# One of four scaled one-hots built by VectorE, and two splits put later in the first gate build

### Which function is being tuned?

```python
i1 = jnp.take_along_axis(top_i[:, :, 0], best_j // PEER_TOPK, axis=-1)
i2 = jnp.take_along_axis(top_i[:, :, 1], best_j % PEER_TOPK, axis=-1)
expert = i1 * PEER_KEYS + i2
g = jax.nn.softmax(best_s, axis=-1)
u = jnp.take(u_tab, expert, axis=0)
act = jax.nn.gelu(jnp.einsum('thkd,td->thk', u, xc).astype(jnp.float32), approximate=False) * g
vv = jnp.take(v_tab, expert, axis=0)
return jnp.einsum('thk,thkd->td', act.astype(vv.dtype), vv)
```

### Which lines change?

VectorE makes only three `hot2` a step, ScalarE scales three, and VectorE writes the fourth scaled one-hot straight into `hot2g` with one tensor_scalar (compare, then multiply), announced by a semaphore of its own that TensorE also waits for. The split of the first table tile and of the tokens moves from after step 3 to after step 47 on both engines. The gate steps inside the dense loop stay as they were.

```diff
--- before.py
+++ after.py
@@ -246,6 +246,7 @@
         shifted, exped, sel_ready, sel_turned, sel_copied, expert_ready = (
             sem("shifted"), sem("exped"), sem("sel_ready"), sem("sel_turned"), sem("sel_copied"), sem("expert_ready"))
         hot1_ready, hot2_ready, hot2g_ready = sem("hot1_ready"), sem("hot2_ready"), sem("hot2g_ready")
+        last_ready = sem("last_ready")
         g_done, g_copied = sem("g_done"), sem("g_copied")
         gates_early = sem("gates_early")
         gates_stored = [sem("gates_stored0"), sem("gates_stored1")]
@@ -839,6 +840,8 @@
                 pe.wait_ge(sel_copied, taken)
                 pe.wait_ge(hot1_ready, s + 1)
                 pe.wait_ge(hot2g_ready, s + 1)
+                if taken == 1:
+                    pe.wait_ge(last_ready, s + 1)
                 after(pe, g_copied, s - 1)
                 j = t % 2
                 for x in range(4):
@@ -1171,11 +1174,11 @@
                 h = (h_a, h_b)[n]
                 copy(whole(h[:, 0]), whole(h_raw[n])).then_inc(h_hi_ready, 1)
 
-            def scale_hot(s, col, t):
+            def scale_hot(s, col, t, tokens=4):
 
                 act.wait_ge(hot2_ready, s + 1)
                 after(act, g_done, s - 1)
-                for x in range(4):
+                for x in range(tokens):
                     last = A(hot2g[:, t % 2, x, :], hot2[:, t % 2, x, :], ACT.Copy, scale=sel_t[:, 2, bass.ds(col + x, 1)])
                 last.then_inc(hot2g_ready, 1)
 
@@ -1231,7 +1234,7 @@
 
             def early_step(i, Q, t, opens):
 
-                scale_hot(4 * i + t, 16 * i + 4 * t, t)
+                scale_hot(4 * i + t, 16 * i + 4 * t, t, tokens=3)
                 if not opens:
                     copy_gates(4 * i + (t - 1), Q % 2, 16 * i + (4 * t - 4 - 64 * Q), t + 3)
                     return
@@ -1243,12 +1246,12 @@
             for Q in range(4):
                 for t in range(4):
                     early_step(4 * Q, Q, t, t == 0)
-                if Q == 0:
-                    split_u(0, 0, 0, 0)
-                    split_h(0)
                 with act.Fori(4 * Q + 1, 4 * Q + 4) as i:
                     for t in range(4):
                         early_step(i, Q, t, False)
+                if Q == 2:
+                    split_u(0, 0, 0, 0)
+                    split_h(0)
             copy_gates(FIRST_STEPS - 1, 1, 60, 3)
             flush(3)
 
@@ -1682,6 +1685,19 @@
                 tt(hot1[:, j], each(sel_t[:, 0, :], col), iota.unsqueeze(1).broadcast_to(four),
                    ALU.is_equal).then_inc(hot1_ready, 1)
 
+            def first_keys(s, col, t):
+
+                j = t % 2
+                dve.wait_ge(sel_copied, 1)
+                after(dve, hot2g_ready, s - 1)
+                tt(hot2[:, j, 0:3], sel_t[:, 1, bass.ds(col, 3)].unsqueeze(2).broadcast_to((P, 3, P)),
+                   iota.unsqueeze(1).broadcast_to((P, 3, P)), ALU.is_equal).then_inc(hot2_ready, 1)
+                after(dve, g_done, s - 1)
+                tt(hot1[:, j], each(sel_t[:, 0, :], col), iota.unsqueeze(1).broadcast_to(four),
+                   ALU.is_equal).then_inc(hot1_ready, 1)
+                ts(hot2g[:, j, 3, :], iota, sel_t[:, 1, bass.ds(col + 3, 1)], sel_t[:, 2, bass.ds(col + 3, 1)],
+                   ALU.is_equal, ALU.mult).then_inc(last_ready, 1)
+
             def split_u(k, t):
                 dve.wait_ge(u_hi_ready, k + 1)
                 tt(whole(u_lo[:, t % 2]), raw_u[:, t % 4, :], whole(u_hi[:, t % 2]).bitcast(F32),
@@ -1757,12 +1773,14 @@
             norm_block(0, 2, 1)
             all_done(dve)
             for t in range(4):
-                hot_keys(t, 4 * t, t, 1)
-            split_u(0, 0)
-            split_h(0)
-            with dve.Fori(1, 16) as i:
-                for t in range(4):
-                    hot_keys(4 * i + t, 16 * i + 4 * t, t, 1)
+                first_keys(t, 4 * t, t)
+            for lo, hi in ((1, 12), (12, 16)):
+                with dve.Fori(lo, hi) as i:
+                    for t in range(4):
+                        first_keys(4 * i + t, 16 * i + 4 * t, t)
+                if lo == 1:
+                    split_u(0, 0)
+                    split_h(0)
 
             def norm_y(part):
```

### Where does the old version spend its time?

How to read it: one execution, slowest core, us unless ns; L and a number is a source line. 1 busy time by engine, 2 the same in 40 slices (tenths; PEclk the granted TensorE clock), 3 DMA queues, 4 the chain that set the end, 5 groups by cost and what they waited for, 6 DMA issues and landing times.

```text
span 3143.8 us, 48188 instructions
## 1 busy us (share of the span) xinstructions
PE 2867.9 (91%) x15143; PEld 2415.2 (77%) x15143; DVE 2253.3 (72%) x4052; ACT 1419.4 (45%) x2746; POOL 660.4 (21%) x396
## 2 busy tenths in 40 slices
PE   4777779998998868999999999989999999999997
PEld 3666666564654457999889889879999999999996
DVE  5976515663763577889999989867676777777676
ACT  3432134442212396456666666734444444444443
POOL 3103015320210002433333333421111111111110
PEclk9988999999999999999999999999999999999998
DMA  6527632211333327765766666599777777777773
GB/s 249 192 107 297 234 127 81 80 55 54 112 119 130 121 108 262 225 200 180 235 223 214 203 227 235 168 372 327 274 279 271 282 273 279 272 282 275 273 278 118
DMA packets 227748, 651.70 MB, mean 207 GB/s; under 512 B 15328, under 2 KB 132448, under 8 KB 202464
## 3 DMA queue, kind: packets, MB, share of 16 engines
q1 hardware_dynamic: 188960, 447.47, 41.2%
q0 software_dynamic: 19200, 136.32, 12.1%
q10 hardware_dynamic: 19520, 67.11, 5.5%
HBM read 591.60 MB, written 59.24 MB: 207 GB/s over the span
## 4 chain that ended last, share of the span: by engine, by line
PE 48%; issue 24%; DVE 10%; POOL 8%; DMA 4%; DVEq 3%; ACT 2%; SPq 1%; PEld 0%; PEldq 0%; POOLq 0%; ACTq 0%
PE ps L810 33%; POOL v_lo L1949 8%; PE ps L522 6%; PE ps L537 4%; DVE arena L1411 3%; DMA gate_in<-gate_scratch 1%; DMA arena<-in_weights 1%; DMA ring<-in_weights 1%; PE ps L711 1%; PE ps L593 1%; PE ps L515 1%; PE ps L784 1%; DVEq L1551 1%; DVE small L1529 1%; DVE small L1527 1%
## 5 line engine op out<-in xcount | busy, mean ns | idle before, releaser
L810 PE MATMUL ps<-h_b,u_hi 128*128 128x384 f32 x2048 | 525.5, 337 | 10.7 <-DVE u_lo L1687 10.7
L810 PE MATMUL ps<-v_hi,c_hi 128*128 128x512 f32 x1280 | 502.1, 392 | 4.3 <-POOL v_lo L1949 4.1
L810 PE MATMUL ps<-v_lo,c_hi 128*128 128x512 f32 x1280 | 501.8, 392 | 0.0
L810 PE MATMUL ps<-v_hi,c_lo 128*128 128x512 f32 x1280 | 500.7, 391 | 0.0
L1949 POOL TENSOR_TENSOR v_lo<-raw_v,v_hi 128x1024 fp32r<-128x1024 f32 x128 | 318.7, 2490 | 677.0 <-ACT v_hi L1156 677.0
L810 PEld LDWEIGHTS ps<-h_b,u_hi 128*128 128x128 f32 x2048 | 375.7, 189 | 21.5 <-issue 7.0
L810 PE MATMUL ps<-h_a,u_hi 128*128 128x256 f32 x2048 | 384.4, 288 | 6.6 <-DVE u_lo L1687 6.6
L1167 ACT CAST c_hi<-coef 128x256 fp32r<-128x256 f32 (+1 forms) x256 | 117.8, 460 | 588.9 <-PE ps L810 320.3
L810 PE MATMUL ps<-h_b,u_lo 128*128 128x384 f32 x1024 | 345.4, 337 | 0.0
L537 PE MATMUL ps<-n_hi,w_hi 128*128 128x256 f32 (+1 forms) x704 | 265.6, 377 | 71.1 <-DVE arena L1621 26.3
L810 PEld LDWEIGHTS ps<-h_a,u_hi 128*128 128x128 f32 x2048 | 322.0, 193 | 10.3 <-DVE u_lo L1687 7.2
(11 more groups left out here) (187 smaller groups left out, 5169.0 us busy)
## 6 DMA issues: line engine op xcount, KB each, us to landing
raw_u<-in_table SPq DMA_DIRECT2D x256, 512.0 KB, 5.3
raw_v<-in_table SPq DMA_DIRECT2D x256, 512.0 KB, 4.1
ring<-in_weights SPq DMA_DIRECT2D x44, 2048.0 KB, 7.9
gate_scratch<-staged ACTq DMA_DIRECT2D x8, 4096.0 KB, 13.6
arena<-in_weights ACTq DMA_DIRECT2D x24, 1024.0 KB, 9.6
gate_in<-gate_scratch SPq DMA_DIRECT2D x64, 384.0 KB, 5.6
gate_in<-gate_scratch SPq DMA_DIRECT2D x64, 256.0 KB, 4.3
gate_scratch<-staged ACTq DMA_DIRECT2D x2, 3840.0 KB, 16.8
```

Of the source, the lines that this page charges most:

```text
L810: last = mm(out, a, b_, start=start and x == 0, stop=stop and x == len(pairs) - 1, skip_group_check=True)
```

### What were the times without the change?

| | |
|---|---|
| median of the runs | 3143.03 us |
| the profiled execution | 3145.57 us |
| its span | 3143.8 us |
| TensorE matmul busy | 2867.9 us (91%) |
| VectorE busy | 2253.3 us (72%) |
| ScalarE busy | 1419.4 us (45%) |
| GpSimd busy | 660.4 us (21%) |
| mean granted TensorE clock | 0.973 |

### What was predicted before the run?

ScalarE was taken to bound the first gate build: its step falls from 1.65 to 1.40 us, 0.25 us saved in some 58 steps, 14.5 us, with zero for the moved splits. 3143 - 14 = 3129 us, range 3122 to 3137.

### Faster or slower?

The edit hardly moved the run time (-0.4%).

The changed kernel takes 3134.12 us (median of 7 runs, 3132.19 to 3140.1), the kernel before 3145.21 us (median of 7 runs, 3142.8 to 3153.05). The ratio is 0.996, 95% interval 0.9949 to 0.9971: faster by 0.4%, about 11 us between the medians.

What follows compares the result with a forecast made beforehand.

Steps and rivals of the forecast that it cites:

- ScalarE bounds the build: First gate build: ScalarE sets the 1.65 us step, having no gap, while VectorE waits 0.35 us and TensorE 0.52 us.
- VectorE's extra work: Build step: VectorE's 1.27 us loses perhaps 0.13 for the narrower comparison, gains about 0.2 for the fused one: 1.34 us.
- The step that was mis-sized: Build step: ScalarE's three scalings make 0.89 + 0.47 = 1.36 us; 1.40 us expected with three engines close, 0.25 us saved.
- The sum: First gate build: 0.25 us saved in some 58 steps, 14.5 us; whole kernel 3143 - 14 = 3129 us.
- The splits cost the same wherever they stand: Splits of tile and tokens in the build: about 6.0 us of steps in either place, so moving them counts zero.
- The clock: TensorE in the build: clock rises earlier, worth 1 or 2 us; a fall at the late gap loses about 2 us.
- The way to end slower: Build: VectorE's third two-operand instruction and extra wait make steps 1.8 us, clock falls late: about 3155 us; slower 0.05.
- The saving reaches the end: After the build: first products stand behind its last matmuls on the same engine, so the 14 us reach the end.

### Why was the prediction right?

**The main cause.** ScalarE set the pace of the 64 steps of the first gate build, and the change takes one of its four scalings away. The step goes from 1.65 to 1.45 us and the build from 116.66 to 103.04 us. With this part of the change alone the build took 103.42 us and the kernel 3134.22 us; with the other part alone, the later splits, the build took 116.08 us and the time was 0.9992 of the kernel before (0.9983 to 1.0002).

**ScalarE bounds the build: right.** The prediction took ScalarE for the engine that sets the step. It was busy 29.3 of 30 us there, VectorE 23.2. A step was four scalings and a copy, 1.18 + 0.47 us. After the change it is 0.90 + 0.48 us where nothing holds it up.

**VectorE's extra work: near enough.** The fused instruction was taken at 0.2 us and costs 0.25 us from its start to the next one's; leaving 128 columns out of the comparison brings 0.14 us (0.69 to 0.55 us long), where 0.13 was taken. So VectorE pays about 0.11 us a step for 0.29 us taken from ScalarE. How such an instruction grows with its width is seen in two others of the kernel after, which multiply by one column operand:

```profile
L1662 DVE TENSOR_SCALAR arena<-cst,mod 128x128 f32<-128x128 f32 x16 | 3.3, 279 | 0.0
...
L1767 DVE TENSOR_SCALAR hot2g<-staged,small 128x1024 f32<-128x1024 f32 x1 | 0.8, 752 | 0.0
```

From 279 to 752 ns is 0.53 ns a column, against 1.08 ns a column between the comparisons of 384 and 512 columns, which are tensor_tensor. By the Trainium skill, "VectorE: DVE Perf Modes", section "The perf-mode tier table (the rule you actually need)", a tensor_scalar on fp32 data in SBUF runs at twice the rate of a tensor_tensor. By that table, the trace agrees on these two: their slopes stand at 2.1 to 1. It agrees less well on two with two column operands, of 256 and 512 columns, which took 413 and 588 ns, 0.68 ns a column.

**The step that was mis-sized: 1.40 us, 0.25 us saved a step.** It is 1.45 us, 0.20 us saved. The prediction added up ScalarE's own work to 1.36 us and put only 0.04 us on top for three engines being close. What the trace shows instead, in ScalarE's and TensorE's timeline of the kernel after:

```profile
1126.63 0.58 ACT L1188 COPY staged<-ps 128x512 f32 x1
...
1127.25 0.98 ACT L1182 ACTIVATE hot2g<-hot,sel_t 128x128 f32<-128x128 f32 x3
...
1128.15 0.56 ACT L1188 COPY staged<-ps 128x512 f32 x1
...
1128.43 2.39 PE L848 MATMUL ps<-hot2g,hot 128*128 128x128 f32 x16 [0.57 <-ACT hot2g L1182]
1128.61 0.98 ACT L1182 ACTIVATE hot2g<-hot,sel_t 128x128 f32<-128x128 f32 x3
...
1129.71 0.59 ACT L1188 COPY staged<-ps 128x512 f32 x1
```

Three of four steps lose time against 1.37 us, in two ways. The first comes once a pass of the loop of four steps: up to 0.62 us pass from a copy's start to the scaling's instead of 0.47, with no other engine named. The branch of ScalarE's own loop, line 1249, stands there. In the kernel after it comes 0.07 to 0.08 us behind the copy's start (1126.70 us here), in the kernel before it came about 0.1 us ahead of it, during the fourth scaling (1121.41 us, the copy at 1121.51). The branches from 1120 to 1135 us, first of the kernel before, then of the kernel after:

```profile
L1249 ACTq COMPARE_BRANCH  x1: 40/40/40, 1121.4 to 1121.4; - x1
```

```profile
L1249 ACTq COMPARE_BRANCH  x2: 45/52/58, 1126.7 to 1132.6; - x2
```

The scaling behind the branch starts 0.48 to 0.63 us after the copy in the kernel after, and 0.47 us after it in nearly every pass of the kernel before. In the one pass of the kernel before where the branch came late, 0.19 us behind the copy's start, it was 0.76 us.

The second way is larger: the copy comes up to 1.10 us after the scaling's start instead of 0.90. TensorE started at 1128.43, when the scaling before had ended at 1128.23, and the copy waits for those matmuls. Scaling, matmul, copy and the next scaling but one form a ring over two steps, since the copy of a step stands between the scalings of the next two. Here it is 0.98 + 0.20 + 1.28 + 0.46 us, 2.92 us, which is longer than two steps of ScalarE's own 1.36 us. In one of the fastest pairs it is 0.98 + 0.11 + 1.17 + 0.47 us, 2.73 us, as long as ScalarE's own two steps:

```profile
1142.20 0.98 ACT L1182 ACTIVATE hot2g<-hot,sel_t 128x128 f32<-128x128 f32 x3
...
1143.29 1.13 PE L848 MATMUL ps<-hot2g,hot 128*128 128x128 f32 x8 [0.23 <-issue]
...
1144.46 0.57 ACT L1188 COPY staged<-ps 128x512 f32<-128x512 f32 x1
...
1144.93 0.98 ACT L1182 ACTIVATE hot2g<-hot,sel_t 128x128 f32<-128x128 f32 x3
```

So the ring is no fixed bound of 2.92 us: it is level with ScalarE at best and has no slack for a late start. With four scalings the same ring needs 0.30 us more, 3.03 to 3.22 us, which the two steps of 1.65 us before the change covered. That the branch and the ring make up the 0.09 us is read from the rows and was not tried by itself. VectorE's ceiling was tried: with two of four one-hots on VectorE, ScalarE's share falls by another 0.29 us and the plain step is still 1.45 us, now all VectorE's, which is busy 30.00 of 30 us.

**The sum: near, in part by luck.** Expected were 58 steps of 0.25 us, 14.5 us, rounded to 14. The build became 13.6 us shorter, which is 0.21 us for each of all 64 steps: less a step than expected, but in more of them. Two steps with a store, away from the splits, gained 0.33 us each, the first three copies, at a low clock, come 0.5 us earlier, and 0.3 us are two odd steps, 1.94 and 1.69 us, of the one trace of the kernel before. That the two errors, in the size and in the number of steps, cancel is luck. The medians differ by 11.1 us, and the ratio's interval, 9 to 16 us of 3145, holds 13.6. The measured 3134.12 us lies 5 us over the predicted 3129; 2 us of that are the kernel before, which had 3143.03 us in three runs and 3145.21 us in seven.

**The splits cost the same wherever they stand: right.** The prediction counted zero for their move, with a price of 6.0 us in either place; the price was about 1 us too low in both places, which cancels. Over plain steps they cost 6.9 us early (two slow steps of 7.64 + 2.52 us less two of 1.65) and, in the kernel after, 7.3 us late (7.05 + 2.39 + 1.83 + 1.82 less four of 1.45), and about half a microsecond of that is a store which falls into the same place. The move is worth 0.4 us with the fused one-hot (103.42 to 103.04 us) and at most 0.6 us without (116.66 to 116.08 us).

**The clock: as described.** The prediction let the clock rise for good earlier and fall again at the late gap. The first stretch of 25 us has 0.80 granted instead of 0.69, since the fall behind the early splits is gone. It falls in the new place: after 6.10 us of idle TensorE it is 0.50, and the next steps take 2.39, 1.83 and 1.82 us at TensorE's lower rate, the first of them with the store. By the Trainium skill, "TensorE: Matmul & The Clock Gate", section "Why this matters for your kernels", idle gaps between bursts of matmuls send TensorE back to half rate. The rows on this gap agree.

**The way to end slower: did not happen.** VectorE's third instruction with two column operands and TensorE's extra wait were feared to make a step of 1.8 us. VectorE is busy 28.3 of 30 us in the changed build (23.2 before), so its slack was nearly used up, but not overdrawn: its three starts add up to 0.25 + 0.47 + 0.61 us, 1.33 us of a step of 1.45 us.

**The saving reaches the end: right.** From the first dense product to the end the kernel takes 1939.9 us before and 1939.0 us after.

### What carries over to other kernels?

When one engine sets the pace of a short stage and its neighbour is idle a third of a microsecond a step, moving a quarter of the work in one fused instruction can pay, even if it costs the neighbour a whole fixed price. Count afterwards what each engine's starts add up to, the ring through the double buffers (scale, multiply, copy, scale), and what the pacing engine's own loop needs: the new step is at least the longest of these, not the old bound less what was taken away, and where two are level, as here, delays of a tenth of a microsecond are no longer absorbed. Moving more of the same work is worth little once the two engines are equal, as the run with two of four one-hots on VectorE showed: ScalarE was relieved by 0.29 us a step and the plain step stayed at 1.45 us.

### What did the runs show of the hardware?

An idle gap on TensorE was followed by the lower clock at step 48 as at step 4, although in the one case TensorE had run at full clock for over 60 us and in the other for 3 us. The idle time was between 6.00 and 6.50 us in all six traces. Behind it TensorE worked at 0.50 granted for 4.3 us in the kernel before and 5.3 us with the fused one-hot alone, both early, and for 6.0 us in both traces of the whole change, 5.8 us with the late splits alone and 3.2 us with two of four one-hots on VectorE, all late. The rows of the kernel before, behind its early gap (the third number from the end is the granted clock):

```profile
1102.00:1107.00 5.00, 3.94 (x17) 3.68 (x18) 3.04 (x6) 4.22 (x13) 0.00 (x0) 0.50 0.00 0
1107.00:1112.00 5.00, 3.53 (x25) 3.02 (x26) 3.98 (x7) 5.00 (x16) 0.00 (x0) 0.99 0.00 0
```

What this adds is small here, since a step's matmuls, 1.13 us at 2.4 GHz, need 1.8 us at 1.2 GHz, and the step at full clock is 1.45 us or 1.65 us anyway.

In a short loop, a branch costs time only where the engine's work does not cover it: ScalarE's branch once in four steps left the 0.47 us from copy to scaling as they were with four scalings a step, in nine of eleven passes of the kernel before and in all with the late splits alone. With three and with two it stretched them to between 0.48 and 0.63 us, in every trace.
